# Splitting the late modulation products, and a changed order around the routing, in a two-layer diffusion step

### What does this kernel compute?

```python
def trunk_layer(x, mods, lp, cache):
    sh1, sc1, g1, sh2, sc2, g2 = mods
    h = rmsnorm(x, lp['norm1']) * (1.0 + sc1) + sh1
    mix, ctx_tensors = token_mixers(h, lp, cache)      # attention, gated DeltaNet, RWKV-7
    x = x + g1 * mix
    h = rmsnorm(x, lp['norm2']) * (1.0 + sc2) + sh2
    x = x + g2 * moe_ffn(h, lp)
    return x, ctx_tensors

def moe_ffn(h, lp):
    ...
    scores = jax.nn.sigmoid(jnp.einsum('nd,de->ne', x, lp['moe_router']).astype(jnp.float32))
    sel = scores + lp['moe_bias'].astype(jnp.float32)
    grp = jnp.sum(lax.top_k(sel.reshape(n, N_GROUPS, N_EXPERTS // N_GROUPS), 2)[0], axis=-1)
    _, gidx = lax.top_k(grp, TOPK_GROUPS)
    ...                                                # top 8 of 64 experts, weights normalised
    routed = routed_experts(x, eidx, ew, lp['moe_w_gu'], lp['moe_w_down'])
    shared = swiglu(x, lp['shared_w_gu'], lp['shared_w_down'])
    return (routed + shared).reshape(B, T, D)
```

### What was edited?

Block 2 of each layer, and block 0 of layer 1 when it is made ahead in layer 0, are made as two halves of two quarters. Each half has a PSUM tile of its own. ScalarE copies the first half to SBUF, VectorE adds the second to it. Block 2's first half stays where the block was, its second half comes after the values, and its transposes after the first two scores. The first half of the block ahead comes after the fourth attention head of the eight, its second half where the block was. In the routing ScalarE takes the sigmoid of the router's logits directly from PSUM for both groups, into separate columns, and VectorE no longer copies them. The shared expert's gate-up products go to the banks of the two routes and start before the copies of the rows are waited for. The last norm's weights are loaded during layer 1's expert stage into the space of hT instead of after its end. Not shown below: the sizes of the score buffer, the renamed operands and the removed semaphores.

```diff
@@ -121,6 +121,14 @@
+def halved(la, j):
+    return j == 2 or (j == 0 and la > 0)
+
+
+def counted(la, j):
+    return [0, 2] if halved(la, j) else [0, 1, 2]
+
+
 def chunk_convs(c):
@@ -160,18 +168,19 @@
     t += [(("cqT", g), "A") for g in range(2)] + [(("ckvT", b), "A") for b in range(3)]
     t += [(("conv",) + q, "A") for q in CONVS[8:10]]
-    t += [(("qT", k), "A") for k in range(2)] + [(("qpe", g), "V") for g in range(2)] + [(("ada", l, 2), "A")]
+    t += [(("qT", k), "A") for k in range(2)] + [(("qpe", g), "V") for g in range(2)] + [(("half", l, 2, 0), "A")]
     t += [(("qpeT", g), "A") for g in range(2)]
-    t += [(("kT", h), "A") for h in range(HEADS)] + [(("modT", l, 2), "V"), (("decay",), "V")]
-    t += [(("v", b), "V") for b in range(3)]
-    t += [(("score", g, h), "A") for g, h in ATTEND[0:2]]
+    t += [(("kT", h), "A") for h in range(HEADS)] + [(("decay",), "V")]
+    t += [(("v", b), "V") for b in range(3)] + [(("half", l, 2, 1), "V")]
+    t += [(("score", g, h), "A") for g, h in ATTEND[0:2]] + [(("modT", l, 2), "V")]
     for i, (g, h) in enumerate(ATTEND):
         t += [(("pT", g, h), "V")] + [(("score",) + q, "A") for q in ATTEND[i + 2:i + 3]]
         t += [(("gate",) + GATES[i], "A"), (("mla", g, h), "V")]
+        t += [(("half", l + 1, 0, 0), "A")] if i == 3 and ahead_parts(l) else []
     t += [(("qkT", g, s), "A") for g in range(2) for s in range(2)]
     t += [(("row", g, d), "A") for g in range(2) for d in range(2)]
     t += [((s, g), "V") for g in range(2) for s in ("kk", "qk")] + [(("kS", 1), "V"), (("qS", 1), "V")]
-    t += [(("ada", l + 1, 0), "A")] if ahead_parts(l) else []
+    t += [(("half", l + 1, 0, 1), "V")] if ahead_parts(l) else []
     t += [((s, g), "A") for g in range(2) for s in ("wdT", "gdT")]
@@ -186,7 +195,7 @@
     t += [(("out", n, g), "V") for n in range(2) for g in range(2)]
     t += [(("h2", g, n), "VA"[g]) for g in range(2) for n in range(2)]
-    t += [(("route", g), "V") for g in range(2)]
+    t += [(("route", g), "A") for g in range(2)]
     t += [(("rows", g, n), "A") for g in range(2) for n in range(2)]
@@ -280,6 +290,12 @@
 def build(nc, a, consts, outs):
     tiles = Tiles()
+
+    def shared_banks(l):
+        early = [tiles.bank(l, ("route", g)) for g in range(2)]
+        rest = [n for n in range(8) if n not in early + [tiles.bank(l, ("pos",))]]
+        return rest[0:4] + early + rest[4:5]
+
     y_prompt, y_sample, new_ckv, new_kpe, new_gdn, new_rwkv = outs
@@ -467,7 +483,7 @@
         xs1 = v3(W1[:, 0:2048], 2)
         xo = v3(PR[:, 4096:6144], 2)
-        normf = W1[:, 0:D]
+        normf = HT[:, 0:D]
@@ -587,7 +601,7 @@
                     held = held_by(l, i)
                     slot = PIECES[l][i][1]
-                    if held and held[0] == "ada" and held[3] < 3:
+                    if held and held[0] == "ada" and held[3] in counted(*held[1:3]):
                         sp.wait_ge(ada_used, parts_used(l, held))
@@ -658,6 +672,9 @@
                 for u in range(2):
                     main_pair(u, u, True)
+                if l == LAYERS - 1:
+                    sp.dma_start(normf, a["norm_f"].rearrange("(a n) -> a n", a=1).partition_broadcast(128)
+                                 ).then_inc(normf_in, 16)
                 with sp.Fori(1, PAIRS_MAIN // 2) as it:
@@ -702,8 +719,6 @@
             sp.wait_ge(x_done, LAYERS + 1)
-            sp.dma_start(normf, a["norm_f"].rearrange("(a n) -> a n", a=1).partition_broadcast(128)
-                         ).then_inc(normf_in, 16)
             for g, dst in enumerate((y_prompt, y_sample)):
@@ -768,10 +783,24 @@
                     pe.nop().then_inc(narrow_turns, 1)
+                def ada_half(la, j, i):
+
+                    b = tile(l, ("half", la, j, i))
+                    for q in (2 * i, 2 * i + 1):
+                        w = v3(piece(("ada", la, j, q))[:, :], 2)
+                        pe.nop().then_inc(narrow_turns, 1)
+                        for k in range(2):
+                            for t in range(4):
+                                last = pe.matmul(b[32 * t:32 * t + 32, :], cT[:, 2 * q + k, :],
+                                                 w[:, k, 512 * t:512 * t + 512], start=q == 2 * i and k == 0,
+                                                 stop=q == 2 * i + 1 and k == 1, skip_group_check=True)
+                        last.then_inc(ada_used if q == 2 * i else filled, 1)
+                    pe.nop().then_inc(narrow_turns, 1)
+
                 def turn_ada(la, j):
                     b = tile(l, ("modT", la, j))
-                    need(l, ("ada", la, j))
+                    need(l, ("half", la, j, 1) if halved(la, j) else ("ada", la, j))
                     for k in range(4):
@@ -887,7 +915,6 @@
                         last = mm(b[:, 0:384], ukv[:, k, 256 * h:256 * h + 128], ckvT[:, k, :], k == 0, k == 1)
                     last.then_inc(filled, 1)
-                turn_ada(l, 2)
                 b = tile(l, ("decay",))
@@ -901,6 +928,7 @@
                         last = mm(b, ckvT[:, k, 128 * blk:128 * blk + 128], w, k == 0, k == 1)
                     last.then_inc(filled, 1)
+                ada_half(l, 2, 1)
                 need(l, ("qpeT", 1))
@@ -912,6 +940,7 @@
                 for q in ATTEND[0:2]:
                     score(*q)
+                turn_ada(l, 2)
                 for n, (g, h) in enumerate(ATTEND):
@@ -921,8 +950,8 @@
                     for q in ATTEND[n + 2:n + 3]:
                         score(*q)
-                    if n == 0:
-                        pe.wait_ge(mod_ready, 2 * l + 2)
+                    if n % 4 == 0:
+                        pe.wait_ge(mod_ready, 2 * l + 1 + n // 4)
                     gate(*GATES[n])
@@ -930,6 +959,8 @@
                                   q == 0, q == nk - 1)
                     last.then_inc(filled, 1)
+                    if n == 3 and ahead_parts(l):
+                        ada_half(l + 1, 0, 0)
@@ -1039,8 +1070,8 @@
                             last = mm(b[:, c0:c0 + 64], qkT[1][:, s, h, :], S0g[:, d, h, :], True, True)
                     last.then_inc(filled, 1)
-                for la, j, q in ahead_parts(l):
-                    ada_part(la, j, q)
+                if ahead_parts(l):
+                    ada_half(l + 1, 0, 1)
@@ -1220,15 +1251,15 @@
                 bk = tile(l, ("pos",))
                 need(l, ("route", 1))
-                need(l, ("rows", 1, 1))
                 w = v3(piece("shared")[:, :], KD)
-                sh_banks = [n for n in range(8) if n != tiles.bank(l, ("pos",))]
+                sh_banks = shared_banks(l)
                 sums, xy, tb, gb = sh_banks[0:4], sh_banks[4:6], sh_banks[6], tiles.bank(l, ("pos",))
                 gub = xy
                 for g in range(2):
                     for k in range(KD):
                         last = mm(P[:, gub[g], :], hT[:, k, 128 * g:128 * g + 128], w[:, k, :], k == 0, k == KD - 1)
                     last.then_inc(sh_full, 1)
+                need(l, ("rows", 1, 1))
@@ -1595,6 +1626,8 @@
                     dst = gateB[:, w, q, 512 * h:512 * h + 512].rearrange("p (q k) -> p k q", k=4)
                     done(act.activation(dst, v3(f(l, name), 4), ACT.Copy), name)
+                    if n == 3 and ahead_parts(l):
+                        stage_ada(l + 1, 0)
@@ -1647,8 +1680,6 @@
                                                   bias=ngc[:, d, g, h:h + 1])
                         done(last, name)
-                if ahead_parts(l):
-                    stage_ada(l + 1, 0)
                 for g in range(2):
@@ -1730,8 +1761,8 @@
                 columns(1)
                 for g in range(2):
-                    act.wait_ge(logit_v, l * 4 + (2 * g + 1))
-                    act.activation(sm["scores"], sm["scores"], ACT.Sigmoid).then_inc(logit_a, 1)
+                    name = ("route", g)
+                    done(act.activation(sm["scores"][:, 64 * g:64 * g + 64], f(l, name)[:, 0:EXPERTS], ACT.Sigmoid), name)
                 for g in range(2):
@@ -1885,6 +1916,11 @@
                                                      modT[:, l, 3 * which, kk, 0:1], ALU.mult, ALU.add)
                         done(last, name)
+
+                def second_half(la, j):
+                    name = ("half", la, j, 1)
+                    dve.wait_ge(empty["A"], tiles.emptied(l, ("half", la, j, 0)))
+                    done(tt(stage, stage, f(l, name), ALU.add), name)
@@ -2030,13 +2066,14 @@
                         tt(qpe[:, 1, :], qpe[:, 1, :], rt[:, 0, 0:256], ALU.add).then_inc(qpe_ready, 1)
                         done(dve.nop(), name)
-                take_ada(l, 2)
                 name = ("decay",)
                 dve.tensor_scalar(sm["ngc"], f(l, name)[:, 0:16], -1.0, None, ALU.mult)
                 done(dve.tensor_copy(sm["gcs"], f(l, name)[:, 0:32]), name)
                 for blk in range(3):
                     name = ("v", blk)
```

(39 more changed lines are left out.)

### Where does the old version spend its time?

How to read it: one execution, slowest core, us unless ns; L and a number is a source line. 1 busy time by engine, 2 the same in 40 slices (tenths; PEclk the granted TensorE clock), 3 DMA queues, 4 the chain that set the end, 5 groups by cost and what they waited for, 6 DMA issues and landing times.

```text
span 2057.4 us, 36676 instructions
## 1 busy us (share of the span) xinstructions
PE 1861.8 (90%) x14647; PEld 1048.0 (51%) x14710; DVE 718.0 (35%) x1412; ACT 568.4 (28%) x1177; POOL 306.7 (15%) x373
## 2 busy tenths in 40 slices
PE   5998687779999999999869978798799999999995
PEld 2465587645444444444324647785444444444442
DVE  1232566543322322222222226664433222223222
ACT  1233353421222222222222325432212222222222
POOL 0010234016800000000000103150286000000000
PEclk9999887979999999999979987899899999999998
DMA  9834400145999999999567340002389999999991
GB/s 380 315 122 169 172 6 2 56 179 224 386 384 382 373 380 379 382 377 378 232 206 270 127 169 9 5 3 84 150 314 382 379 378 381 380 382 379 376 379 56
DMA packets 93036, 518.66 MB, mean 252 GB/s; under 512 B 12132, under 2 KB 17892, under 8 KB 35972
## 3 DMA queue, kind: packets, MB, share of 16 engines
q1 hardware_dynamic: 81024, 505.64, 63.3%
q10 hardware_dynamic: 11908, 11.55, 1.8%
HBM read 515.27 MB, written 1.90 MB: 251 GB/s over the span
## 4 chain that ended last, share of the span: by engine, by line
PE 82%; DVE 10%; DMA 3%; issue 2%; ACT 1%; DVEq 1%; PEldq 0%; ACTq 0%; PEld 0%; SPq 0%
PE P L1286 22%; PE P L739 21%; PE P L1322 11%; PE P L1268 9%; PE P L1334 8%; PE P L947 5%; DVE W L1851 2%; DVE PR L2386 2%; PE P L765 2%; DVE PR L1851 2%; DMA ring<-in_ada_w 2%; DVE ring L1851 1%; DMA ring<-in_w_in 1%; PE P L1251 1%; DMA W<-in_norm 0%
## 5 line engine op out<-in xcount | busy, mean ns | idle before, releaser
L1286 PE MATMUL P<-ring,PR 128*64 128x512 f32 x2080 | 457.6, 592 | 2.1 <-DVE PR L2386 1.4
L1286 PEld LDWEIGHTS P<-ring,PR 128*64 128x64 f32 x2080 | 151.4, 137 | 295.3 <-issue 295.3
L739 PE MATMUL P<-ring,hT 128*128 128x512 f32 (+2 forms) x640 | 266.8, 582 | 20.6 <-ACT PR L1740 9.1
L1322 PE MATMUL P<-W,z 128*64 128x512 f32 x1040 | 237.5, 598 | 2.3 <-ACT z L1766 2.3
L1851 DVE TENSOR_TENSOR PR<-P,PR 128x512 f32<-128x512 f32 (+1 forms) x136 | 87.0, 680 | 398.2 <-ACT PR L1775 378.0
L739 PEld LDWEIGHTS P<-ring,hT 128*128 128x128 f32 x640 | 126.7, 211 | 156.4 <-issue 138.7
L1268 PE MATMUL P<-z,PR 128*128 128x128 bf16 x2080 | 178.2, 219 | 0.1
L1775 ACT ACTIVATE PR<-P 128x512 bf16<-128x512 f32 x130 | 70.5, 594 | 366.2 <-PE P L1322 366.2
L1268 PEld LDWEIGHTS P<-z,PR 128*128 128x128 bf16 x2080 | 135.7, 98 | 52.1 <-issue 52.1
L1334 PE MATMUL P<-PR,z 128*128 128x512 bf16 x457 | 145.2, 389 | 15.6 <-DVE z L1851 7.0
L1268 PE MATMUL P<-z 128*128 128x128 bf16 x1040 | 142.9, 219 | 0.0
(11 more groups left out here) (376 smaller groups left out, 2338.2 us busy)
## 6 DMA issues: line engine op xcount, KB each, us to landing
ring<-in_moe_w_gu SPq DMA_DIRECT2D x130, 2048.0 KB, 10.3
W<-in_moe_w_down SPq DMA_DIRECT2D x130, 1024.0 KB, 8.6
ring<-in_ada_w SPq DMA_DIRECT2D x24, 2048.0 KB, 10.4
ring<-in_w_in SPq DMA_DIRECT2D x20, 1024.0 KB, 11.6
ring<-in_w_out SPq DMA_DIRECT2D x4, 2048.0 KB, 8.1
ring<-in_shared_w_gu SPq DMA_DIRECT2D x2, 2048.0 KB, 7.7
ring<-in_w_in SPq DMA_DIRECT2D x4, 672.0 KB, 5.1
PR<-in_gdn_conv ACTq DMA_DIRECT2D x6, 384.0 KB, 17.9
```

Source lines behind the costliest of these rows:

```text
L739: return pe.matmul(out, lhsT, rhs, start=start, stop=stop)
L1286: last = pe.matmul(P[64 * s:64 * s + 64, gb, :], xe[i][:, k, 64 * s:64 * s + 64], v3(ring[s0 + s][:, :], KD)[:, k, :], start=k == 0, stop= ...
L1322: last = pe.matmul(P[64 * s:64 * s + 64, xy[h], :], aeT[i][:, f, 64 * s:64 * s + 64], down[s0 + s][:, f, 512 * h:512 * h + 512], start=f = ...
```

### How long did it take before?

| what | value |
|---|---|
| time, median of 3 runs (lowest, highest) | 2054.69 us (2052.63, 2055.06) |
| the profiled execution's own time | 2059.22 us |
| its span | 2057.4 us |
| PE, DVE, ACT, POOL busy | 90%, 35%, 28%, 15% of the span |
| mean granted TensorE clock | 0.941 of full speed |
| HBM reads | 515.27 MB, 251 GB/s over the span, 376 to 386 GB/s in the slices of the expert loops |
| layer 0's mixers and routing, up to the first expert pair's gather | about 0 to 483 us |
| 155.80 to 168.50 us (late block of layer 0) | PE busy 5.58 us, granted clock 0.73, DMA share 0.92 |
| 168.50 to 182.00 us (queries' turn, keys, decay, values) | PE busy 12.72 us, DMA share 0.62 |
| 228.40 to 241.00 us (block ahead) | PE busy 5.17 us, granted clock 0.86, DMA share 0.97 |
| 64 matmuls 128x512 f32 of the output projection, layer 0 | 27.75 us |
| last step of choosing the experts in layer 0 (VectorE, L2344) | 463.45 to 463.98 us |

### Did it help?

The edit saved 2.4% of the run time.

The changed kernel takes 2007.11 us (median of 4 runs, 2004.55 to 2009.61), the kernel before, run beside it, 2054.88 us (4 runs, 2052.63 to 2058.41). The ratio is 0.9762, with a 95% interval of 0.9745 to 0.978: faster by 2.4%, 47.8 us between the medians, where 40.5 us were forecast. The profiled execution took 2009.61 us with a span of 2007.8 us, 49.6 us shorter than the span before.

What follows compares the result with a forecast made beforehand. TensorE's chain before the experts stops three times for modulation weights; expert loops, PE-bound, keep their length. 8.8 + 8.7 + 12.1 - 1.5 + 12.0 + 0.4 = 40.5 us off gives 2014 us, 8 times in 10 between 2007 and 2026.

Steps and rivals of the forecast that it cites:

- The direction: Whole kernel: faster with chance 0.97, within 0.2% 0.02, slower 0.01.
- the three waits: Mixing phase before the experts: TensorE stops three times for modulation weights, 10.57, 10.48 and 12.13 us.
- block 2's waits: Late block of each layer: other work between the halves hides the transfers, giving 8.8 us in layer 0, 12.1 in layer 1.
- The block ahead: Layer 1's block 0, made in layer 0: splitting its halves gives 10.48 - 1.81 = 8.7 us.
- VectorE had room: Ahead of the decay inputs: VectorE stood idle 13.45 us, so it has room for its new 0.7 us addition.
- Minus 1.5 us for additions and changed order in attention: Mixing phase: 1.5 us in all taken off the gain for VectorE's additions and attention's changed order.
- Routing: Shared-expert matmuls start right behind the transposes; of 4.5 + 2.5 us, 6.0 gained per layer, 12.0 in all.
- The last norm's weights: End of the kernel: these weights held up the end for 0.40 us, counted as 0.4 us gained.
- The rival: Attention stalls on modulation or banks, expert weights are not there, all gains given back: 2060 us; slower 0.01.

### Why was the prediction right on the main mechanism and 7 us short?

The main cause of the gain: before, the second two quarters of three modulation blocks (block 2 of both layers, and block 0 of layer 1, made ahead in layer 0) were requested only when TensorE had used the first two, in whose buffers they go. TensorE had nothing else to do then, and stood three times for two transfers of 2 MB each, 10.57, 10.48 and 12.13 us. Set apart, the halves of block 2 leave 12.2 us of other work under the late transfers, those of the block ahead more (from 188.3 to 213.7 us), and no wait is left. The three blocks give 34.0 of the 49.6 us by which the profiled execution is shorter. In the kernel before, with nothing changed but these transfers cut to an eighth, the time fell from 2057.44 to 2031.64 us. In the changed kernel, putting block 2's halves back together gave back 22 us (ratio 0.9868 against 0.9762; 23.8 us in its own stages), and putting the block ahead's together 15 us (8.8 us in its own stages). The second cause is the routing, 14.6 us, nearly all from the shared expert's banks.

The forecast was 2014 us, 40.5 us off, in a range of 2007 to 2026; measured were 2007.11 us and 47.8 us off. That is the very edge of the range, and the ratio 0.9762 on the 2054.69 us that the forecast started from would be 2005.8, outside it. The direction, the three waits and the routing's wait were right. Two steps of the sum failed: attention was taken to lose 1.5 us and got shorter, and block 2's waits, 20.9 us for both layers, were worth 25.1. Term by term:

- **Block 2's waits, 8.8 and 12.1 us forecast: right in mechanism, 4.2 us too small.** The stages gave 10.49 and 14.58 us. I counted the wait less one quarter's product, but two more things lay behind it: the first score waited 0.83 us for the values' copy, which the second half now covers, and the block's transposes (about 0.5 us) left the stage. In layer 1, 0.8 us more were matmuls behind the wait at half speed (eight of the queries' transposes took 1.88 us, and 1.06 after). The Trainium skill says in "DMA: Bandwidth & Descriptors", section "Rules for kernel authors", to issue a DMA early, compute, and wait for it late; here this turned waits of 10.57 and 12.13 us into none.
- **The block ahead, 8.7 us: right.** Its stage lost 12.69 us, and its first half, now in attention, costs 3.72 us there (25.38 us with it in layer 0, 21.66 without in layer 1): 8.97 us. Putting its halves back together gives 8.8 us, when attention is compared with a slow first head on both sides (26.95 and 23.23 us). I had priced each half at full cost wherever it stands and VectorE's addition as extra. In fact the second half costs only 1.43 us where it stands (38.02 us in layer 0 with it, 36.59 in layer 1 without), since TensorE waits for VectorE there anyway; the sum comes out nearly the same. That VectorE had room, 13.45 us of idle time, was right.
- **Minus 1.5 us for additions and changed order in attention: the step that failed in sign.** The forecast had no measured row for it. Attention became 1.56 us shorter in layer 1, and 1.53 in layer 0 when its inserted half is taken out: 3.1 us gained, not 1.5 lost. The transposes now fill part of a gap of TensorE ahead of the first head, 1.05 instead of 1.73 us of idle time remain, and in this profile the clock stays at its full 2.4 GHz level (granted clock 1.00 in attention, 0.93 before). In layer 1 that is shown: with the transposes moved behind the first head, attention took 23.68 us against 21.66 (some 1.2 us of it slower matmuls, the rest the transposes' own time). With the long waits back but the transposes in the gap it took 21.63, and with short transfers in the old order 24.39: there the order does it, not the wait. In layer 0 it is not shown: four other kernels with the same order and the same gap of 1.05 us had the first head's gate matmuls at half speed (2.07 instead of 1.16 us), and their attention took 26.94 to 26.96 us (23.23 without the inserted half), as slow as before. So the 1.53 us of layer 0 are luck of this one profile, and what sets the clock there stays open.
- **Routing, 12.0 us: right, discounted without need.** The rows held 7.0 us per layer (4.5 of waiting, 2.5 of half speed), I took 6.0; measured were 7.10 and 7.48, 14.58 in all. In the two stretches up to and within the shared matmuls layer 0 lost 4.57 and 2.53 us. With the old banks and the old wait for the copies of the rows, but direct sigmoids, the routing took 37.59 us, with the new banks but the old sigmoids 34.32 and 33.76, with both new 33.30 and 33.22, with both old 40.40 and 40.70. So the banks carry it, and the two parts don't add up: each alone shortens the same wait.
- **The last norm's weights, 0.40 us: right, 0.31 measured.** From the last addition to the norm's final step the end takes 5.38 us instead of 5.69.
- **The rival, stalls in attention and expert weights not yet there: none.** The two stretches with the expert loops kept their length within 0.9 us (698.28 and 556.87 us before, 699.11 and 557.07 after).

The misses add up: 1.7 and 2.5 us on block 2, 0.3 on the block ahead, 4.6 on attention, 2.6 on routing, 11.6 us in all before rounding. Less the 2.1 us lost in all other stages (the norm's gain is counted there) and the 0.4 us forecast for the norm, they give the 9.1 us by which the spans' 49.6 us exceed the forecast's 40.5. By the medians the excess is 7.3 us. Some of the other stages vary by several us from profile to profile (see the end), so the sum is exact for these two profiles only.

### What carries over to other kernels?

When a ring buffer makes the second half of a product's weights wait for its first half, don't run the halves back to back: put work at least as long as the transfer between them (12.2 us of work hid these with some 2 us to spare), at the price of one more PSUM tile and an addition, and look for a stretch where another engine's chain is the longer one, since there the half costs less than its length. Price a transfer's wait as the length of the whole stage against the same stage without it, and not as the wait alone, because evictions and a lowered clock hide behind it. Before a gain of 1 or 2 us in a stage is put down to the order of instructions, look at the same stage in other kernels that leave it alone: here that showed one gain to hold in one layer only. Give early work the banks that come free first, before shortening what empties the others.

### What did the runs show of the hardware that was not expected?

The stage from the first triangular solve to the output projection, which no kernel here changes, took 142.9 to 149.2 us in sixteen measurements (eight kernels, two layers). The kernel before has 149.11 and 145.16 us, the changed kernel 145.91 and 149.00: the difference of -3.20 and +3.84 us is nothing of the change. VectorE is busy for the same time (95.6 us in layer 0); what differs is TensorE's busy time and its granted clock. The kernel with block 2's halves together, in the same view as above:

```profile
248.27:391.62 143.35, 116.84 (x2521) 109.98 (x2521) 95.56 (x186) 64.03 (x110) 44.65 (x40) 0.89 0.04 11
1254.65:1397.91 143.26, 116.40 (x2520) 109.55 (x2521) 93.61 (x182) 63.65 (x110) 44.64 (x40) 0.89 0.04 11
```

against 122.5 us busy at 0.85 in the 149.00 us stretch. The granted clock alone doesn't order them (145.91 us also has 0.89); why they differ was not settled. So a part worth 8.8 us in its own stages read as 15 by the medians, and stages are the better measure. The Trainium skill, in "TensorE: Matmul & The Clock Gate", section "What's actually happening", says that "the default state is throttled, and activity releases the throttle". The trace agrees in kind as far as gaps of 1.72 to 1.73 us ahead of the first head always had half-speed matmuls behind them, in six cases of six. Behind gaps of 1.04 to 1.05 us in the same place the matmuls ran at full speed in all five kernels in layer 1 and in one of five in layer 0, so the length of the gap alone doesn't tell the clock behind it.

While GpSimd splits the rows, some of VectorE's small operations of the choosing take about nine times as long. The timeline of the changed kernel, layer 0:

```profile
426.27 0.23 DVE L1882 TENSOR_TENSOR small<-small,consts 128x64 f32<-128x64 f32 x1
...
434.22 2.12 POOL L2557 TENSOR_TENSOR z<-PR 128x1024 bf16<-128x1024 f32 x1
434.23 2.19 DVE L1882 TENSOR_TENSOR small<-small,consts 128x64 f32<-128x64 f32 x1
```

The same operation takes 0.23 us for the first group and 2.19 us for the second, as long as the GpSimd operation beside it. Choosing ended at 443.15 us, 0.9 us before the counting matmuls behind the shared ones started (444.09 us), so a still earlier shared expert could bring little more; this bound is argued, no run tests it. The Trainium skill, in "GPSIMD Engine Reference", section "Specifications", says that GpSimd's SBUF interfaces are shared with VectorE, with contention for VectorE instructions that have two SBUF inputs; this operation has two, and the 2.19 us agree.
